# Low parts of a held weight chunk moved behind the norm's loop, and the first weighted tile formed on VectorE

**Trace summary.** How to read it: one execution, slowest core, us unless ns; L and a number is a source line. 1 busy time by engine, 2 the same in 40 slices (tenths; PEclk the granted TensorE clock), 3 DMA queues, 4 the chain that set the end, 5 groups by cost and what they waited for, 6 DMA issues and landing times.

```text
span 3386.6 us, 59316 instructions
## 1 busy us (share of the span) xinstructions
PE 3359.8 (99%) x19724; PEld 2932.6 (87%) x19724; DVE 2241.5 (66%) x2887; ACT 1751.6 (52%) x2601; POOL 539.0 (16%) x504
## 2 busy tenths in 40 slices
PE   9999999999999999999999999999999999999999
PEld 7888888888888888888888888888888888888888
DVE  7878587777744565555555599856687655655544
ACT  5555665555544454445444455554565554444433
POOL 1214111111100011111100066511100111111000
PEclk9999999999999999999999999999999999999999
DMA  6534545555566555555566655545556655555665
GB/s 212 162 113 154 184 162 189 189 190 186 185 193 186 174 180 186 186 191 186 186 190 185 219 176 179 186 154 159 172 191 197 189 187 192 186 186 191 183 193 172
DMA packets 175604, 616.19 MB, mean 182 GB/s; under 512 B 20865, under 2 KB 21409, under 8 KB 175137
## 3 DMA queue, kind: packets, MB, share of 16 engines
q1 hardware_dynamic: 175088, 609.84, 56.5%
q10 hardware_dynamic: 432, 5.24, 0.4%
HBM read 610.81 MB, written 4.19 MB: 182 GB/s over the span
## 4 chain that ended last, share of the span: by engine, by line
PE 95%; DVE 3%; issue 1%; ACT 1%; DMA 0%; POOL 0%; DVEq 0%; SPq 0%; POOLq 0%; ACTq 0%
PE acc L460 60%; PE acc L463 30%; PE ps_wide L384 1%; DVE weights_low L309 1%; PE acc L475 1%; ACT weights_high L302 0%; PE ps_narrow L2529 0%; PE ps_wide L2505 0%; PE acc L478 0%; DVE halves_memory L561 0%; DMA weights_raw<-in_w_diff_branch 0%; DVE halves_memory L2988 0%; DMA x_T<-in_x 0%; PE ps_scale L2910 0%; PE ps_wide L2516 0%
## 5 line engine op out<-in xcount | busy, mean ns | idle before, releaser
L460 PE MATMUL acc<-moving_halves,weights_high 128*128 128x512 f32 x6336 | 2009.2, 398 | 1.7 <-DVE x_T L2798 1.7
L309 DVE TENSOR_TENSOR weights_low<-weights_raw,weights_high 128x1024 fp32r<-128x1024 f32 (+2 forms) x1176 | 1437.8, 1236 | 737.1 <-ACT weights_high L302 735.8
L302 ACT ACTIVATE weights_high<-weights_raw 128x1024 fp32r<-128x1024 f32 (+2 forms) x1176 | 1212.2, 1032 | 783.5 <-PE acc L463 763.1
L463 PEld LDWEIGHTS acc<-moving_halves,weights_low 128*128 128x128 f32 x6336 | 1191.3, 188 | 280.2
L463 PE MATMUL acc<-moving_halves,weights_low 128*128 128x256 f32 x6336 | 1246.7, 278 | 0.0
L460 PEld LDWEIGHTS acc<-moving_halves,weights_high 128*128 128x128 f32 x6336 | 968.2, 189 | 12.5 <-issue 9.7
L460 PE MATMUL acc<-gated_halves,weights_high 128*128 128x512 f32 x2024 | 635.8, 395 | 0.0
L555 ACT ACTIVATE cross_products<-acc 128x256 f32<-128x256 f32 x505 | 193.2, 383 | 683.1 <-PE acc L463 683.0
L463 PEld LDWEIGHTS acc<-gated_halves,weights_low 128*128 128x128 f32 x2024 | 380.4, 188 | 89.7
L578 POOL TENSOR_TENSOR stage_scratch<-unscaled,token_scale 128x256 f32<-128x256 f32 x260 | 215.0, 827 | 1298.9 <-DVE unscaled L561 814.4
L463 PE MATMUL acc<-gated_halves,weights_low 128*128 128x256 f32 x2024 | 398.0, 278 | 0.0
(11 more groups left out here) (381 smaller groups left out, 1983.8 us busy)
## 6 DMA issues: line engine op xcount, KB each, us to landing
weights_raw<-in_w_in SPq DMA_DIRECT2D x271, 512.0 KB, 3.9
weights_raw<-in_ffn_up SPq DMA_DIRECT2D x176, 512.0 KB, 4.4
weights_raw<-in_ffn_w_gate SPq DMA_DIRECT2D x176, 512.0 KB, 4.1
weights_raw<-in_ffn_w_up SPq DMA_DIRECT2D x176, 512.0 KB, 4.7
weights_raw<-in_ffn_w_down SPq DMA_DIRECT2D x160, 512.0 KB, 3.9
weights_raw<-in_ffn_down SPq DMA_DIRECT2D x80, 512.0 KB, 3.7
weights_raw<-in_w_out SPq DMA_DIRECT2D x64, 512.0 KB, 4.1
weights_raw<-in_ffn_w_down SPq DMA_DIRECT2D x32, 256.0 KB, 2.7
```

The source lines that it names most:

```text
L302: core.nc.scalar.activation(core.high[:, slot, k0:nk, :].rearrange("p a b -> p (a b)"), core.raw[:, slot, k0 * P:nk * P], ACT.Copy).then_i ...
L309: core.nc.vector.tensor_tensor(core.low[:, slot, k0:nk, :].rearrange("p a b -> p (a b)"), core.raw[:, slot, k0 * P:nk * P], core.high[:, s ...
L460: core.nc.tensor.matmul(acc[:, t % 2, :, :], core.high[:, u % SLOTS, k, :], parts[:, prod.first[t] + k0 + k, :, :], start=(k0 + k == 0), s ...
L463: core.last = core.nc.tensor.matmul(acc[:, t % 2, 0, :], core.low[:, u % SLOTS, k, :], parts[:, prod.first[t] + k0 + k, 0, :], start=False ...
```

**Timings so far.**

| what | before |
|---|---|
| median of 3 runs | 3388.98 us |
| profiled execution, its own time | 3388.34 us |
| its span | 3386.6 us |
| PE busy | 3359.8 us (99%) |
| DVE busy | 2241.5 us (66%) |
| ACT busy | 1751.6 us (52%) |
| PE matmuls | 19724 |
| chain that ended last | PE 95%, DVE 3%, issue 1%, ACT 1% |

**Task.**

```python
# first_block
x = x + rms_norm(y, post_mix_norm[l])
h = rms_norm(x, pre_ffn_norm[l])
y = conv_ffn(h, ffn_up[l], ...)          # hid = h @ up, then convolution, gelu, down
x = x + rms_norm(y, post_ffn_norm[l])
# hybrid_layer
x = x + 0.5 * swiglu(rms_norm_2(x, ffn1_norm), ffn1_w_gate, ffn1_w_up, ffn1_w_down)

def rms_norm(x, w):
    y = x * lax.rsqrt(jnp.mean(x * x, axis=-1, keepdims=True) + EPS)
    return y * w
```

**Patch.** In the residual norm the two low parts of the held chunk move from before and behind `variance` to the end of VectorE's program for the norm. ScalarE's high parts move behind the root. ScalarE makes two products ahead of the root, gain times x and gain times y for tile 0; VectorE multiplies the second with the token scale and adds them, which gives `full[0]`. The loop over x then starts with a pair (0, 2) instead of two single tiles. The loads are not touched.

```diff
     def act(self, act):
         core = self.core
         if self.how == "residual":
-            self.held.high(act)
+            act.wait_ge(core.y_gained, (KT - 1) * self.prod.full0 + 1)
+            core.nc.scalar.activation(self.full[:, 0, :], core.x[:, 0, :], ACT.Copy, scale=self.g(0)).then_inc(core.first_parts, 1)
+            core.nc.scalar.activation(self.full[:, 1, :], self.y(0, 1), ACT.Copy, scale=self.g(0)).then_inc(core.first_parts, 1)
             self.y_scale.root(act)
             core.nc.scalar.activation(self.y(KT - 2), self.y(KT - 2), ACT.Copy,
                                       scale=core.v(self.y_gain, KT - 2)).then_inc(core.y_gained, 1)
+            self.held.high(act)
             for k in range(KT):
-                act.wait_ge(core.x_ready, self.xs + k + 1)
-                core.nc.scalar.activation(self.full[:, k, :], core.x[:, k, :], ACT.Copy, scale=self.g(k)).then_inc(core.full_ready, 1)
+                if k:
+                    act.wait_ge(core.x_ready, self.xs + k + 1)
+                    core.nc.scalar.activation(self.full[:, k, :], core.x[:, k, :], ACT.Copy, scale=self.g(k)).then_inc(core.full_ready, 1)
...
         elif self.how == "residual":
-            self.held.low_first(dve)
             self.y_scale.variance(dve)
-            self.held.low_second(dve)
             self.y_scale.refine(dve)
             self.y_scale.ready(dve)
             dve.wait_ge(core.y_gained, (KT - 1) * (self.prod.full0 + 1))
-            groups = [(0, 1), (1, 1)] + [(k, 2) for k in range(2, KT, 2)]
+            n = 3 * self.prod.full0
+            dve.wait_ge(core.first_parts, n + 2)
+            core.nc.vector.tensor_tensor(self.full[:, 1, :], self.full[:, 1, :], core.rs[:, :], ALU.mult).then_inc(core.first_parts, 1)
+            dve.wait_ge(core.first_parts, n + 3)
+            core.nc.vector.tensor_tensor(self.full[:, 0, :], self.full[:, 0, :], self.full[:, 1, :], ALU.add).then_inc(core.full_ready, 1)
+            groups = [(0, 2), (2, 2)] + [(k, 2) for k in range(4, KT, 2)]
...
             self.add_squares(dve, 0, 2, 2, after=3)
+            self.held.low_first(dve)
+            self.held.low_second(dve)
```

More of the change, by code:

```diff
@@ L181, in __init__ @@
         self.full_used, self.full_ready = (self.sem(n) for n in ("full_used", "full_ready"))
+        self.first_parts = self.sem("first_parts")
         self.y_gained, self.squares_added = self.sem("y_gained"), self.sem("squares_added")
```

**Outcome.** The kernel now needs 1.0% more time.

The changed kernel took 3422.5 us (median of five runs, 3422.03 to 3425.12); the kernel before took 3388.09 us in the five runs beside them. The ratio is 1.0105, with a 95% interval of 1.0094 to 1.0115: slower by 34.4 us.

The account below looks back on a forecast made before the run. The prediction took TensorE, busy 99% of the span, to bound the kernel. It summed 15.0 + 14.2 + 2 x 2.4 = 34 us of loss and forecast 3423 us, range 3416 to 3429.

Parts of the forecast that it names:

- TensorE is the limit: Whole kernel: TensorE is busy 99% of the span, so its stall at either place goes straight into the time.
- The delay of the second half: Full product from k = 8: TensorE stalls about 15.0 us at the second place, 14.2 us at the first.
- VectorE's last additions: End of the norm, second place: they end at 1196.13 us, and the two low parts follow to 1197.4.
- The slow clock: Second half of each full product, after the stall: clock at its lower level, costing 2.4 us each.
- The early start: First matmul of the full product: about 1 us forward at each place, lost in the stall.
- The strongest other way: Fourth load released by another low_ready count before its need: 3387 us; chance of within 0.2% was 0.02.

**Why the prediction was right.**

The main cause of the slower time is a load that waits for the moved work. At each of the two places (the first ahead of the convolved feed-forward, the second ahead of the next layer's) an up projection opens with the full product, on unsplit float32 weights. Its fourth weight load, needed from the ninth of its sixteen steps on (k = 8), goes into the raw slot of the held chunk, the one that is split within the norm. The chunk's low parts still read that slot. With those low parts at the end of VectorE's program for the norm, the load was issued at 1214.47 us, 0.04 us behind the last of them, and TensorE stood idle for 15.24 us in the middle of the full product (16.36 us at the other place). With the same change but a separate buffer for that one load the kernel took 3387.57 us against 3387.62 us of the kernel before: the whole loss was gone. With the low parts moved alone it took 3421.47 us.

**TensorE is the limit, so a stall there is the loss.** The prediction said so from the 99% busy share. It held: the two places together grew by 34.0 us and the kernel by 34.4 us. Nothing was given back later.

**The delay of the second half.** The prediction had the second half (k = 8 on) begin later by 15.0 us at the second place and 14.2 us at the first: VectorE's end of the norm, the two low parts and 3.8 us for landing, against the end of k = 7. Measured from the idle start of each place, the second half began 28.84 us in, against 13.75 us before (taken at the refill's issue, 1186.25), which is 15.1 us; at the first place 28.91 us against 14.26 us (437.99), which is 14.65 us. From issue to the next matmul it took 3.9 and 4.0 us. The prediction called these numbers the stall, and they are the delay. The idle time itself was 15.24 and 16.36 us; at the first place it is some 2 us longer than predicted, mostly as the first half was done 1.7 us earlier than before.

**A small part of that sum was luck.** The prediction left VectorE's last additions where they were and added 1.3 us behind them, though the two low parts also leave the front of the program. With the low parts moved alone the load was issued 24.28 us behind the idle start (1189.11 to 1213.39), 0.7 us earlier than the 24.95 us of the full change, at either place. So the work taken from the front does bring the end forward, and the rest of the change takes that back. The prediction priced neither, and the two cancel.

**The slow clock paid once more.** The prediction put 2.4 us on each second half, from the granted clock of 0.85 over the full product before. The second halves took 8.80 us (1218.36 to 1227.16) and 9.42 us (452.54 to 461.96), against 6.96 us at either place before. That is 1.8 us at the second place and 2.5 us at the first. Together with the delays, 15.1 + 14.65 + 1.8 + 2.5 = 34.0 us, where the prediction had 34. The Trainium skill, "TensorE: Matmul & The Clock Gate", section "HAM oscillation — how this bites in real kernels", puts the penalty at the throttled time times (1 - 1.2/2.4). The trace agrees roughly: after the stall TensorE worked some 4.1 us at 0.50 at the second place and 5.3 us at the first, an estimate of 2.0 and 2.7 us by that rule, and 1.8 and 2.5 us were measured.

**The early start is worth nothing behind the stall.** The prediction gave it 1 us at each place and called it lost in the stall. The waits before the full product fell from 4.47 to 3.36 us and from 4.68 to 3.36 us, but the full change (34.4 us over the kernel before) was no faster than the low parts moved alone, without the new first tile (33.9 us over it). Without the stall the early start is worth little too: the version with the separate buffer kept the wait at 3.35 us and measured no gain, and the first tile formed on VectorE, with the low parts left where they were, gave 3389.09 us, no measurable difference. There the first place took 0.9 us less than before and the second 1.2 us more, with 1.15 us spent waiting for the second tile.

**The strongest other way** was that another count would release the load in time. The load's issue 0.04 us behind the low part (0.03 us at the first place) speaks against it, and the separate buffer, which takes the wait away, rules it out. When the low parts stood directly behind the loop over x, the kernel took 3400.84 us: the loss follows the position of the low parts, as a load that waits on them must.

**What to carry to other kernels.**

Before you move a read of a buffer later in one engine's program, ask what waits to overwrite that buffer, and when its contents are needed. Here 1.3 us of VectorE work (the low parts of one weight chunk), whose result only the next body multiplies with, was the last reader of a slot whose next load takes about 4 us and is needed in the middle of a running product. If the work must move, give the load its own buffer, or put the work where issue plus landing still comes ahead of the first use. The runs show only the first of these: with the low parts right behind the loop over x the load still came too late, and 13.2 us were lost.

**What the runs showed of the hardware that was not expected.**

At one of the two places an earlier start of TensorE after an idle time was partly spent at the lower clock. With the separate buffer the full product started at the second place 3.35 us after the idle began instead of 4.68 us, 1.3 us earlier, and it ended only 0.5 us earlier (20.20 against 20.71 us from the idle's start). The windows of that kernel at the second place, TensorE alone (stretch, sum, PE busy, PEclk, DMA share, GB/s), show the clock down to 1.2 GHz before the product starts and up again near 1181:

```profile
1174.00:1175.00 1.00, 0.00 (x0) 0.61 0.98 361
1175.00:1176.00 1.00, 0.74 (x2) 0.50 0.73 299
1176.00:1177.00 1.00, 1.00 (x4) 0.50 0.11 29
...
1180.00:1181.00 1.00, 1.00 (x4) 0.50 0.00 0
1181.00:1182.00 1.00, 1.00 (x6) 0.98 0.00 0
```

In the kernel before, the clock was down until 1181.9, and TensorE worked at it for 4.7 us from its start at 1177.18. Here it worked at it for 5.5 us (1175.26 to 1181.0, less the 0.21 us of waiting), which costs 0.4 us more. With the 0.21 us of waiting that makes 0.6 of the 0.8 us. At the first place it was not so: 6.1 us of work at the lower clock against 6.2 us before, and of 1.1 us of earlier start 0.8 us remained (20.45 against 21.22 us).

The clock can also fall after TensorE has started again. With only the first tile formed on VectorE, the first four matmuls at the second place ran at the upper clock, and it fell at 1177.2, behind them, when TensorE was waiting again. With the low parts behind the loop over x the product went on at 1197.02, and the clock fell at 1197.4. The first of these in windows:

```profile
1176.00:1177.00 1.00, 0.96 (x4) 1.00 0.43 168
1177.00:1178.00 1.00, 0.14 (x1) 0.60 0.10 20
1178.00:1179.00 1.00, 0.70 (x2) 0.50 0.00 0
```

How long the clock stays down differed from place to place: after the first wait at the first place it was down from 427.6 to 434.4 us in the kernel before, but only from 427.1 to 430.6 us in the changed one. That brought the first half of the product in the changed kernel to its end earlier there: 12.55 us behind the idle's start, against 13.59 us at the second place. So the stall of 16.36 us is longer than the one of 15.24 us, and it swallowed the gain.
